# A hybrid streaming-encoder block on eight cores: the second adaLN gate made a block later, and the bias adds of the down projection in two passes

**Trace summary.** One profiled execution on the slowest core, in us unless ns is written; L12 is line 12 of the kernel. 1 busy time (PEld: TensorE's weight loads), 2 busy tenths in 40 slices (PEclk: granted clock), 3 DMA queues, 4 the chain that ended last, 5 costly groups with the idle time before them and its releaser, 6 DMA issues.

```text
span 1169.0 us, 19292 instructions; the slowest of 8 cores (1155.9 to 1169.0 us)
## 1 busy us (share of the span) xinstructions
PE 1102.7 (94%) x6607; PEld 577.5 (49%) x6676; DVE 677.8 (58%) x1159; ACT 437.2 (37%) x773; POOL 175.1 (15%) x159
## 2 busy tenths in 40 slices
PE   1699999979999999999999999999999999999896
PEld 1366776434445677644444444444444444444343
DVE  4548766827653267588877767877032782210566
ACT  2344436824442234584466644456000043320000
POOL 4004011002100000111321021210060000003300
PEclk9999999989999999999999999999999999999898
DMA  9999998998555652498763685636944399654412
GB/s 189 179 138 127 136 158 116 207 188 162 74 73 93 110 90 34 60 182 160 127 127 85 132 148 117 130 75 139 223 72 72 72 187 239 106 81 74 73 56 89
DMA packets 150335, 143.14 MB, mean 122 GB/s; under 512 B 33840, under 2 KB 138688, under 8 KB 149984
## 3 DMA queue, kind: packets, MB, share of 16 engines
q0 software_dynamic: 106736, 87.73, 53.9%
q1 hardware_dynamic: 43504, 54.18, 16.7%
HBM read 203.22 MB, written 16.79 MB: 188 GB/s over the span
## 4 chain that ended last, share of the span: by engine, by line
PE 80%; DMA 6%; DVE 5%; issue 3%; ACT 3%; SPq 2%; POOL 2%; DVEq 0%; ACTq 0%; POOLq 0%
PE bank L161 79%; DMA wb<-w_in 4%; SPq L138 2%; ACT nb L1063 2%; DMA wb<-w_down 1%; POOL x1r L1286 1%; PE bank L531 1%; DVE cbuf L1055 1%; DMA u<-nb 1%; DVE slot L500 1%; DVE fT L1236 0%; ACT sg L1135 0%; DVE x L664 0%; DVE sg L1138 0%; POOL wb L138 0%
## 5 line engine op out<-in xcount | busy, mean ns | idle before, releaser
L161 PE MATMUL bank<-hT,wb 128*128 128x512 bf16 (+4 forms) x2112 | 387.9, 337 | 1.9 <-ACT sg L1135 1.3
L161 PEld LDWEIGHTS bank<-hT,wb 128*128 128x128 bf16 x2112 | 202.2, 98 | 156.8 <-issue 13.9
L161 PE MATMUL bank<-h2T,wb 128*128 128x512 bf16 x1002 | 222.8, 379 | 3.1 <-DVE x L664 1.9
L161 PE MATMUL bank<-wb,fT 128*128 128x512 bf16 x941 | 209.2, 381 | 5.4 <-DMA wb<-w_down 4.4
L161 PEld LDWEIGHTS bank<-h2T,wb 128*128 128x128 bf16 x1024 | 99.5, 98 | 121.5 <-issue 2.9
L161 PEld LDWEIGHTS bank<-wb,fT 128*128 128x128 bf16 x960 | 94.0, 98 | 118.7 <-issue 6.2
L1234 ACT ACTIVATE rr<-bank,pvec 128x512 bf16<-128x512 f32 x128 | 85.1, 683 | 111.1 <-PE bank L161 108.9
L1236 DVE TENSOR_TENSOR fT<-rr 128x512 bf16<-128x512 bf16 x128 | 63.4, 513 | 91.0 <-ACT rr L1234 91.0
L505 ACT ACTIVATE slot<-slot,eps 128x1 f32<-128x1 f32 (+1 forms) x65 | 17.6, 290 | 253.9 <-DVE slot L502 240.2
L1254 DVE TENSOR_TENSOR gt<-bank,g2b 128x512 f32<-128x512 f32 x32 | 21.9, 683 | 123.1 <-PE bank L161 123.1
L138 POOL DMA_DIRECT2D wb<-w_in x40 | 36.0, 925 | 326.3 <-PE bank L161 305.5
(11 more groups left out here) (116 smaller groups left out, 1180.8 us busy)
## 6 DMA issues: line engine op xcount, KB each, us to landing
wb<-w_in POOLq DMA_DIRECT2D x16, 1024.0 KB, 13.3
wb<-w_up POOLq DMA_DIRECT2D x16, 1024.0 KB, 13.2
wb<-w_down POOLq DMA_DIRECT2D x15, 1024.0 KB, 9.9
wada<-w_ada POOLq DMA_DIRECT2D x12, 1024.0 KB, 18.8
wb<-w_in POOLq DMA_DIRECT2D x24, 512.0 KB, 19.6
xt<-xs SPq DMA_DIRECT2D x16, 512.0 KB, 9.7
x<-xs SPq DMA_DIRECT2D x16, 512.0 KB, 5.0
x1d<-x SPq DMA_DIRECT2D x16, 512.0 KB, 3.2
```

The lines of the kernel that those rows point to most:

```text
L161: inst = pe.h.matmul(out, lhsT, rhs, start=self.first, stop=last)
```

**Old kernel.**

- time, median of 3 runs (lowest, highest): 1168.89 us (1168.38, 1169.64)
- profiled execution: its own time: 1170.01 us
- profiled execution: span of the slowest core (core 4): 1169.0 us
- spans of cores 0 to 7: 1167.2, 1155.9, 1165.8, 1157.4, 1169.0, 1160.6, 1164.9, 1156.3 us
- busy: PE, PEld, DVE, ACT, POOL: 1102.7, 577.5, 677.8, 437.2, 175.1 us
- core 4, 375 to 455 us (second GLU inside): DMA share, GB/s: 0.47, 76
- core 4, 185 to 262 us: moved by DMA, mean rate: 13.13 MB, 171 GB/s
- of these, w_ada tiles: issues, each, to landing: 2, 1024.0 KB, 15.2 us

**Reference program.**

```python
mod = c_act @ w_ada + b_ada                      # shift1, scale1, gate1, shift2, scale2, gate2
h = LN(x) * (1 + scale1) + shift1
a_val, a_gate, b_gb, b_gc, b_x, g_a, g_b = split(h @ w_in + b_in)
u = silu(LN(causal_conv31(a_val * sigmoid(a_gate)) + conv_a_b) * ln_a_g + ln_a_b)
v = b_gb * causal_conv3(b_gc * b_x)
merged = sigmoid(g_a) * (u @ w_a_out + b_a_out) + sigmoid(g_b) * (v @ w_b_out)
x = LN(alpha * x + (1 + gate1) * (merged @ w_o + b_o)) * ln1_g + ln1_b
h = LN(x) * (1 + scale2) + shift2
f = relu(h @ w_up + b_up) ** 2
x = LN(alpha * x + (1 + gate2) * (f @ w_down + b_down)) * ln2_g + ln2_b
```

**Modification.** Two w_ada tiles (10 and 11) are loaded at step 0 of the second block's GLU instead of step 22 of the first block's convolutions, and into other memory. The gate is made from them at step 14 of that GLU, its row at step 16, and it is spread at step 20, where the bias of `down` is also scaled by it; before, this was done in the first block's B gate (steps 11, 12, 15) and right after it. In `down` the adds of the scaled bias to row tiles 4 to 7 come in the second pass, and those to tiles 0 to 3 in the third, ahead of the extra load in the last block (`wl`); before, all eight were in the third.

```diff
-    grow = [sb(OFF_BC + i * 512, [8, 128], F32, "grow") for i in range(2)]
...
     def ada_rows(i_):
+        off = (OFF_BC, OFF_TMP + 15872)[i_]
+        grow, r_grow = sb(off, [8, 128], F32, "grow"), newres("grow%d" % i_, off, 512)
...
             wd, rd, idn = ws_get()
-            if gq == 2:
-                for t in range(NT):
-                    x1_bias(t)
-                if last:
+            if gq in (1, 2):
+                for t in range(4):
+                    x1_bias(t if gq == 2 else t + 4)
+                if last and gq == 2:
                     wl, rl = sb(OFF_H[1], [128, 8, 512], BF16, "wl"), newres("wl", OFF_H[1], 8192)
                     dma_group(pool, [(wl, wsrc(w_down, 3 * 1024, 512))], own("wl"), writes=[rl])
...
-        if n in (7, 14, 22):
-            n0 = {7: 6, 14: 8, 22: 10}[n]
+        if n in (7, 14):
+            n0 = {7: 6, 14: 8}[n]
...
-        if n == 11:
+    plan = Plan()
+
+    def scaled_bias(c_, dst, gb_, rg_, off):
+        bst, r_bst = sb(off, [128, D], F32, "bstage"), newres("bst", off, 4096)
+        sp.dma(bst, bc_d[:, c_:c_ + 1024], own("bst"), writes=[r_bst])
+        pool.op(lambda e: e.tensor_tensor(dst, bst, gb_, ALU.mult), reads=[r_bst, rg_], writes=[r_bias])
+
+    def glu1_side(n):
+        if n == 0:
+            for nt in (10, 11):
+                ada_load(nt, OFF_CB + (nt % 2) * 8192, "h%d" % (nt % 2))
+        elif n == 14:
             ada_gate(1)
-        if n == 12:
+        elif n == 16:
             ada_rows(1)
-        if n == 15:
+        elif n == 20:
             ada_spread(1)
+            scaled_bias(5120, bdb, g2b, r_g2, OFF_TMP + 6144)
...
     def after_gb0():
...
-        for c_, dst, gb_, rg_ in ((4096, bob, g1b, r_g1), (5120, bdb, g2b, r_g2)):
-            sp.dma(bst, bc_d[:, c_:c_ + 1024], own("bst"), writes=[r_bst])
-            pool.op(lambda e: e.tensor_tensor(dst, bst, gb_, ALU.mult), reads=[r_bst, rg_], writes=[r_bias])
+        scaled_bias(4096, bob, g1b, r_g1, OFF_TMP + 12288)
...
-    mg1, r_mg1 = token_mix(1, side["P1"], OFF_H[0], OFF_CB + 16384, no_side, no_side, gb1_side, plan.run, after_gb1)
+    mg1, r_mg1 = token_mix(1, side["P1"], OFF_H[0], OFF_CB + 16384, glu1_side, no_side, gb1_side, plan.run, after_gb1)
```

More of the change, by code:

```diff
@@ L477, in ada_gate @@
         dve.op(lambda e: e.tensor_scalar(gcol[i_], gcol[i_], 1.0 / ALPHA, None, ALU.mult), reads=[r_gcol[i_]], writes=[r_gcol[i_]])
-    grow = [sb(OFF_BC + i * 512, [8, 128], F32, "grow") for i in range(2)]
-    r_grow = [newres("grow%d" % i, OFF_BC + i * 512, 512) for i in range(2)]
     def ada_rows(i_):
+        off = (OFF_BC, OFF_TMP + 15872)[i_]
+        grow, r_grow = sb(off, [8, 128], F32, "grow"), newres("grow%d" % i_, off, 512)
         bi = brot.next()
         PEGroup(pe, bank_res[bi]).mm(bank_ap[bi][0:8, 0:128], gcol[i_], identf, [r_gcol[i_], r_identf], last=True)
-        dve.op(lambda e: e.tensor_copy(grow[i_], bank_ap[bi][0:8, 0:128]), reads=[bank_res[bi]], writes=[r_grow[i_]])
-        sp.dma(gd[i_].rearrange("(k p) -> k p", p=128), grow[i_], own("gds%d" % i_), reads=[r_grow[i_]], writes=[r_gd[i_]])
+        dve.op(lambda e: e.tensor_copy(grow, bank_ap[bi][0:8, 0:128]), reads=[bank_res[bi]], writes=[r_grow])
+        sp.dma(gd[i_].rearrange("(k p) -> k p", p=128), grow, own("gds%d" % i_), reads=[r_grow], writes=[r_gd[i_]])
     def ada_spread(i_):
@@ L1371, in gb0_side @@
                 side["ring"][1](i)
-        if n == 11:
+    plan = Plan()
[8 more added lines that the diff above has]
+        elif n == 14:
             ada_gate(1)
-        if n == 12:
+        elif n == 16:
             ada_rows(1)
-        if n == 15:
+        elif n == 20:
             ada_spread(1)
-    plan = Plan()
+            scaled_bias(5120, bdb, g2b, r_g2, OFF_TMP + 6144)
     def after_gb0():
@@ L1383, in after_gb0 @@
         sp.dma(bc, bc_d[:, 0:2048], own("bc"), writes=[r_bc2, r_bc])
-        bst = sb(OFF_TMP + 12288, [128, D], F32, "bstage")
-        r_bst = newres("bst", OFF_TMP + 12288, 4096)
-        for c_, dst, gb_, rg_ in ((4096, bob, g1b, r_g1), (5120, bdb, g2b, r_g2)):
-            sp.dma(bst, bc_d[:, c_:c_ + 1024], own("bst"), writes=[r_bst])
-            pool.op(lambda e: e.tensor_tensor(dst, bst, gb_, ALU.mult), reads=[r_bst, rg_], writes=[r_bias])
+        scaled_bias(4096, bob, g1b, r_g1, OFF_TMP + 12288)
         pp = p1_setup(1, side["ring"], [OFF_CB + 24576 + i * 2048 for i in range(3)], False, 4)
```

**Outcome.** Faster: a run takes 1.0% less time than it did.

The changed kernel takes 1156.8 us (median of three executions, 1156.1 to 1158.4), against 1169.3 us before (median of four). The ratio is 0.9896, with a 95% interval from 0.9877 to 0.9916: about 12.2 us, or 1.0%, faster. The profiled execution took 1156.09 us, with a span of 1155.1 us on the slowest core, again core 4; the other cores end between 1149.8 and 1153.4 us. Before, the cores ended between 1155.9 and 1169.0 us.

The account below looks back on a forecast made before the run. TensorE, busy nearly all the time where the change acts, was taken as the bound, so only its waits count: 6.0 + 2 + 1.3 + 4.4 + 2.7 = 16.4 us, some 14 us for the slowest core; 1155 us, between 1150 and 1163.

Parts of the forecast that it names:

- The merge: First block's merge: TensorE's 6.0 us wait for u comes from two w_ada tiles' traffic; most of it should go.
- The end: Last block's down: splitting POOL's eight adds gets the w_down tile issued 5 us earlier, removing 4.4 us and 2.7 us.
- The slow restarts: Slow matmuls after waits: 2.7 us saved at the end (13.5 against 10.7 us), 2 us at the merge by analogy.
- The work that only moves: The gate's TensorE work only moves to the second GLU, where DMA is about half idle.
- The row's wait of 1.3 us: TensorE's wait for the gate column goes, because the row product now comes two steps after the gate: 1.3 us.
- the sum of 16.4 us: Savings on the slowest core: 6.0 + 2 + 1.3 + 4.4 + 2.7 us.
- 14 us off the slowest core: Gain for the slowest core, some 14 us, since other cores wait less at both places and some traffic remains.
- The other side: Second block's convolution starts late, w_ada loads and gate chain holding POOL; loss exceeds savings, about 1175 us; slower 0.05.

**Why the prediction was right.**

The forecast was 1155 us, between 1150 and 1163; the kernel took 1156.8 us, 12.2 us less than before. Two waits of TensorE went, and with each a slow restart: the one for u at the first merge (6.0 us on core 4 before, none after), because two w_ada tiles no longer fill the DMA queues ahead of it, and the one for the last w_down tile (4.4 us before, none after), because that tile is issued sooner and apart from the extra load. On core 4, the slowest in both profiled executions, the two places gave about equal parts, some 8 us and 7 us.

**The merge.** The prediction said that two w_ada tiles of 1 MB each, sent into full DMA queues at about 194 us, made the last tiles of u late for the first merge, and that without them the 6.0 us of waiting would go. That is shown. With only the gate moved, no core waited more than 0.2 us for u, and the kernel was 0.5% faster; with the whole change, but the two tiles also loaded at the old place and read by nobody, the wait came back (5.0 to 9.7 us by core) and the time was that of the kernel before (ratio 0.9990). The gate's products, its row and its spread, which stayed in their new place in that run, were not the cause. The Trainium skill ("Trainium Kernel Development and Optimization", Key Constraints) says that DMAs from the different engines' queues all run on the same 16 DMA engines and interleave; the trace agrees, for loads issued by POOL slow SyncE's sends of u from 6.1 to 9.7 us.

**The end.** The prediction said that the last w_down tile is late because its issue stands behind eight adds in POOL's queue and because its transfer overlaps that of the extra load, and that splitting the adds would remove the 4.4 us of waiting and a restart of 2.7 us at a low clock. On core 4 the traces show 7.1 us gained from the end of the first pass of `down` on, which is that sum. The tile went out 4.6 us sooner after the third pass's load (5 us were forecast) and landed in 11.3 us and not in 16.0 us. With the split of the adds alone no core waited for the tile, and the kernel was 0.3% faster. The prediction had named both causes without telling them apart: with the extra load issued ahead of all eight adds, the tile's issue stayed late but it landed in 8.4 us and not 16.0 us, and no core waited; with the adds split two and six, the tile again took 15.7 us but was issued some 4 us sooner, and of the four cores compared one waited, 0.9 us. The wait needed both causes; the change eased both, and either remedy is enough.

**The slow restarts.** They were put at 2.7 us at the end, from the rows, and 2 us at the merge, by analogy. At the merge the ten matmuls behind the wait took 4.1 us before (254.02 to 258.12 us), at a granted clock of 0.50, where ten at 1.00 take an estimated 2.2 us (eight take 1.73 us from start to start). So the analogy held, at 1.9 us.

**The work that only moves, and what came with it.** The prediction said that the gate's TensorE work only moves, and that holds: its 64 products (1.6 us, from 224.97 us) and the row's 0.3 us left the stretch before the merge, so that core 4 gained 10.9 us up to the second GLU, where the forecast had 9.3 us, and they came back in that GLU. The row's wait of 1.3 us did go. TensorE on core 4 in the second GLU, after: the row follows without a gap.

```profile
385.96 1.74 PE L161 MATMUL bank<-cact,wada 128*128 128x1 bf16 x64
387.56 5.36 PE L161 MATMUL bank<-hT,wb 128*128 128x384 bf16 x32
392.86 0.38 PE L161 MATMUL bank<-identf,gcol 128*8 128x128 f32 x2
```

From the second GLU to the end of `down`'s first pass the lead falls from 9.74 to 6.80 us. Of this 1.9 us are the moved work, and 1.15 us, which the forecast did not have, are lost in the second block's convolutions: four small products (of cbf and csq) take 1.48 us there, from 418.57 to 420.05 us, where the same four take 0.33 us before. VectorE on core 4, before and then after, and TensorE after:

```profile
419.23 0.22 DVE L922 COPY p<-halo 128x256 bf16<-128x256 bf16 x1
```

```profile
411.51 2.38 DVE L922 COPY p<-halo 128x256 bf16<-128x256 bf16 x1
```

```profile
419.22 0.38 PE L161 MATMUL bank<-cbf,cmask 128*32 128x512 bf16 x1 [0.26 <-ACT cbf L1018]
```

The copy takes 2.38 us while POOL scales the bias of `down` beside it (from 411.45 to 413.80 us), and everything behind it in the chain to cbf comes late. On the other seven cores the copy is ahead of POOL's instruction and takes 0.22 to 0.23 us; there ScalarE's first write of cbf waits for POOL itself, since the staged bias lies in cbf's memory (both start at `OFF_TMP + 6144`), and TensorE loses 0 to 0.9 us. No run puts the scaling elsewhere, so this cost is read from traces alone.

The rest is the other cores and the start. For the same work core 4 became 10.9 - 2.9 + 7.1 = 15.1 us faster, against the sum of 16.4 us; its span fell by 13.9 us, because the same work started later, by chance also 1.15 us, with waits for w_in that changed from 5.9 to 8.2 us. The gap between 16.4 and 15.1 us is about the 1.15 us lost in the convolutions. The forecast took only 14 us off the slowest core because other cores wait less, and the odd ones do: they waited 2.2 to 3.2 us for u before, and their spans fell by 2.5 to 10.8 us, those of the even cores by 12.8 to 16.1 us. How near 1155 us came to 1156.8 us is in part luck: the waits for w_in in the first 110 us, which no term of the forecast covers, differ by 7.6 us between the cores of one execution.

**The other side.** The danger named was that the gate's chain through memory holds POOL, which also issues weights, and delays the second convolution by more than the savings. It does hold POOL, as core 4 shows after the change:

```profile
411.45 2.35 POOL L1377 TENSOR_TENSOR bdb<-bstage,g2b 128x1024 bf16<-128x1024 f32 x1 [31.55 <-DMA bstage<-bc]
413.75 1.82 POOL L138 DMA_DIRECT2D wb<-w_in  x2
```

The next two weight tiles go out at 413.75 us, some 3 us into the convolutions, whose first products start at 410.76 us, where before they went out 3 us ahead of them (415.52 and 418.48 us). No wait for weights came of it. What the chain does cost there is the 1.15 us above, by way of VectorE and cbf.

**What to carry to other kernels.**

A load that is wanted late can be the cause of a wait for something else: look at what was put into the DMA queues before the transfer that is late, not only at that transfer. Where an engine issues loads and also computes, order its instructions so that large loads leave with some microseconds between them and ahead of work that nobody waits for; one move of one instruction did as much here as the split of eight. Where work is moved to a stretch in which its engine is idle, look also at what else its operands and its memory touch there: the scaling on idle POOL cost TensorE 1.15 us by way of VectorE's copy. Work taken from in front of a wait for a DMA gains little while that wait stands; the wait grows (7.9 to 9.7 us on seven cores with the gate's work gone and the tiles loaded at the old place, 2.5 to 6.7 us with both in place).

**What the runs showed that was not expected.**

- The landing time of the last 1 MB tile goes with how far ahead the load before it was issued. Over the eight cores it is 12.5 to 16.0 us with 0.9 us between them (before), 10.0 to 12.8 us with 4.6 us (after), and 8.2 to 11.1 us with 17.5 us (the extra load ahead of all eight adds).
- With the queues full the issue itself is slower: SyncE needed 23.4 us on core 4 for the same 16 sends that took 16.0 us without the two w_ada tiles, and 23.4 us again with the tiles also loaded at the old place.
- The two tiles made the half tiles of weights behind them land in 27 us and not in 9 us, and yet no wait for weights came of it: TensorE waited for the 64 KB sends of u.
